# The expert scatter of a hybrid decoder step in two blocks of four pieces instead of four pairs

## The chip, the cores and the metric

The kernel runs on one core of one Trainium2 chip. The metric is the device time of one execution in microseconds (us); the time of a kernel is the median of its runs. Five engines work side by side: PE (matrix multiply, with its weight loader PEld), DVE (vector work), ACT (activations and copies), POOL and SP (here they issue transfers).

## The reference

One inference step of a two-layer decoder for 256 prompt tokens and 8 x 8 sample tokens, 320 tokens in all, in float32. Each layer has four recurrent token mixers and a channel mixer. In the second layer the channel mixer is a top-2-of-8 mixture of experts, and the change lies there:

```python
def swiglu(x, wg, wu, wd):
    return (jax.nn.silu(x @ wg) * (x @ wu)) @ wd

def moe_swiglu(x, w_router, wg, wu, wd):
    logits = (x @ w_router).astype(F32)
    top_v, top_i = lax.top_k(logits, TOP_K)
    top_w = jax.nn.softmax(top_v, axis=-1)
    combine = jnp.einsum('blk,blke->ble', top_w, jax.nn.one_hot(top_i, N_EXPERTS, dtype=F32)).astype(x.dtype)
    y = jnp.zeros_like(x)
    for e in range(N_EXPERTS):
        y = y + combine[..., e:e + 1] * swiglu(x, wg[e], wu[e], wd[e])
    return y
```

The model width is 1024, the hidden width of an expert 2816.

## The kernel before

The kernel is written engine by engine; each engine's program is a fixed list, and semaphores order them against each other. There is no scheduler: what stands first in an engine's code runs first.

The expert stage takes the eight experts one after the other. Each expert works on at most 96 of its tokens. `gather` (L1163) picks these tokens out of all 320 with a selection matrix on PE. Then come nine rounds, r = 0 to 8, over the hidden columns. A round is two calls of `half_round` (L1186, L1187), one for the gate and one for the up projection; each is 16 groups of four matmuls on 32-column strips of the array, 256 columns wide in rounds 0 to 5 and 192 in rounds 6 to 8. Between the two halves of round r stands `hid_turn` for round r - 1: two transposes of 128 x 128 (L1195, L1197). `down` (L1214, L1215) is the down projection, and it leaves the expert's 96 result rows in `yg`.

These rows have to be added to the residual `h`, which lies transposed, 8 tiles of 128 channels by 320 tokens. That is the scatter, and it is done while the next expert's rounds run. `sel_turn` in round 1 makes the turned, weighted selection (L1223), and ACT copies it out (L1705). Then come eight pieces: PE multiplies 128 columns of `yg` with the selection into one of two banks of Q2 (`scatter`, L1232), and DVE adds that bank to `h` (`add_y`, L2419). In float32 each piece is two matmuls. Two banks mean that piece t may not start before addition t - 2 is done:

```python
if t >= 2:
    pe.wait_ge(x["hadd"], e * KT + (c0 * KT + t - 1))
mmul(Q2[:, t % 2, 0:T], yg[0:CAP, t * 128:(t + 1) * 128], selt[0:CAP, :], start=True, stop=True).then_inc(x["scat"], 1)
```

The semaphore `scat` counts pieces, `hadd` additions. The pieces of expert e - 1 stand in the rounds of expert e, behind `hid_turn` and ahead of the second half-round. So they run for seven experts inside the loop; the last expert's eight pieces run in a row after the loop, with the same two banks. On DVE the additions stand ahead of the round's `product` (L2415), which multiplies gate and up and needs the second half-round. The expert weights, 35 slabs per expert, come through ten slots that SP fills (L484) as soon as PE has released one.

Of the kernel before, what the change touches and what calls it, by code (L numbers as in the profile page):

```python
# [128 lines left out]
def trunk_kernel(nc, xT, pT, cst_d, par_d, slabs, xslabs, wsm_d, wr_d, st_conv, st_gdn, st_hg, st_ssd, st_mlc, st_mln, st_mlm,  # L129
# [3 lines left out]
    with ctx:  # L133
# [3 lines left out]
        def sem(name):  # L137
            return ctx.enter_context(nc.semaphore(name))
# [201 lines left out]
        main = {n: sem("x_" + n) for n in X_NAMES}  # L340
# [238 lines left out]
        def _(pe):  # L579
# [69 lines left out]
            for l in range(DEPTH):  # L649
# [508 lines left out]
                def gather(x, e, c0, bank):  # L1158

                    pe.wait_ge(x["sel"], e + (c0 + 1))  # L1160
                    for k in range(KT):
                        for t, (t0, t1) in enumerate(TT):
                            last = mmul((Q0, Q1)[bank][:, k // 4, (k % 4) * CAP:(k % 4 + 1) * CAP],  # L1163
                                        utok[:, t, k * 128:(k + 1) * 128], sel[:, t, :], start=(t == 0), stop=(t == 2))
                    last.then_inc(x["xg_pe"], 1)
# [11 lines left out]
                def half_round(x, e, c0, r, up, bank):  # L1177

                    s, a = divmod(r, 3)
                    w = WID[s]  # L1180
                    wb = ready(x, e, c0, 8 * s + up)[:, 0:8 * w].rearrange("p (k c) -> p k c", k=KT)
                    wa = ready(x, e, c0, 8 * s + 2 + 2 * a + up)[:, 0:8 * w].rearrange("p (k c) -> p k c", k=KT)
                    out = (Q0, Q1)[bank][:, up, 0:w]
                    for k in range(KT):
                        for t in range(3):
                            mmul(out[TW * t:TW * t + TW, :], xg[:, k, TW * t:TW * t + TW], wa[:, k, :], start=(k == 0), stop=(k == KT - 1))  # L1186
                        last = mmul(out[3 * TW:, :], xg[:, k, TW * a:TW * a + TW], wb[:, k, :], start=(k == 0), stop=(k == KT - 1))  # L1187
                    last.then_inc(x["slab_done"], 2 if a == 2 else 1)

                def hid_turn(x, e, c0, r, bank):  # L1190

                    s, a = divmod(r, 3)
                    pe.wait_ge(x["hid"], e * RND + (c0 * RND + r + 1))
                    pe.wait_ge(x["hidt"], e * RND + (c0 * RND + r - 1))
                    nc.tensor.transpose(PJ[:, bank, 0:128], hidr[:, bank, 0:128], ID)  # L1195
                    w = 128 if s < 2 else 64
                    nc.tensor.transpose(PJ[0:w, bank, 128:256], hidr[:, bank, 128:128 + w], ID).then_inc(x["hidt_pe"], 1)  # L1197

                def down(x, e, c0, bank):

                    pe.wait_ge(x["hadd"], e * KT + c0 * KT)
                    pe.wait_ge(x["hidt"], e * RND + (c0 * RND + RND - 1))
                    Y = [Q2[:, 0, 0:256], Q2[:, 1, 0:256], (Q0, Q1)[bank][:, 0, 0:256]]
                    for d in range(FT // 2):
                        w = ready(x, e, c0, 8 * len(WID) + d).rearrange("p (r c) -> p r c", r=2)
                        for r in range(2):
                            f = 2 * d + r
                            if f == 18:
                                pe.wait_ge(x["hidt"], e * RND + (c0 * RND + RND))
                            for q in range(3):  # L1210
                                cols = slice(256 * q, 256 * q + 256)
                                first, end = f == 0, f == FT - 1
                                for t in range(3):
                                    mmul(Y[q][TW * t:TW * t + TW, :], hidT[:, f, TW * t:TW * t + TW], w[:, r, cols], start=first, stop=end)  # L1214
                                last = mmul(Y[q][3 * TW:, :], hidT[:, f, TW * q:TW * q + TW], w[:, r, 768:1024], start=first, stop=end)  # L1215
                        last.then_inc(x["slab_done"], 1)

                def sel_turn(x, e, c0):

                    pe.wait_ge(x["selw"], e + (c0 + 1))  # L1220
                    pe.wait_ge(x["yg"], e + (c0 + 1))
                    for t, (t0, t1) in enumerate(TT):
                        last = nc.tensor.transpose(Q2[0:CAP, 0, t0:t1], selw[0:t1 - t0, t, :], ID[0:t1 - t0, 0:t1 - t0])  # L1223
                    last.then_inc(x["selt_pe"], 1)

                def scatter(x, e, c0, t):

                    if t == 0:
                        pe.wait_ge(x["selt"], e + (c0 + 1))
# [3 lines that stand above are left out]
# [8 lines left out]
                def experts():  # L1241

                    gather(main, 0, 1, 0)
                    for e in range(NE):
                        for r in range(RND):
                            bank = (RND * e + r) % 2
                            if r == 0:
                                pe.wait_ge(main["xg"], e + 2)
                            if e and r == 1:
                                pe.wait_ge(main["yg"], e + 1)  # L1250
                            pe.wait_ge(main["hid"], e * RND + RND + r - 1)
                            half_round(main, e, 1, r, 0, bank)
                            if r:
                                hid_turn(main, e, 1, r - 1, 1 - bank)
                            if e and r == 1:
                                sel_turn(main, e - 1, 1)
                            if e and r and r % 2 == 0:
                                scatter(main, e - 1, 1, r - 2)
                                scatter(main, e - 1, 1, r - 1)
                            half_round(main, e, 1, r, 1, bank)  # L1260
                        if e < NE - 1:
                            pe.wait_ge(main["hid"], e * RND + RND + RND - 1)
                            gather(main, e + 1, 1, 1 - bank)
                        hid_turn(main, e, 1, RND - 1, bank)
                        down(main, e, 1, bank)
                    sel_turn(main, NE - 1, 1)
                    for t in range(KT):
                        scatter(main, NE - 1, 1, t)
# [21 lines left out]
                else:  # L1290
# [37 lines left out]

                    start(main)
                    experts()  # L1330
                    pe.wait_ge(*rt_dve.at(0, "flag"))
                    with pe.If(pe.value_load(flag[0:1, 0:1], min_val=0, max_val=1)):
# [444 lines left out]
        def _(dve):  # L1777
# [69 lines left out]
            for l in range(DEPTH):  # L1847
# [554 lines left out]
                def choose(out, i, x, name, weighted):  # L2402

                    for t, (t0, t1) in enumerate(TT):
                        last = v.tensor_scalar(out[:, t, :], IOTA[:, 0:CAP], RK[:, t, bass.ds(i, 1)],
                                               CB[:, t, bass.ds(i, 1)] if weighted else None, ALU.is_equal,
                                               *([ALU.mult] if weighted else []))
                    last.then_inc(x[name], 1)
# [8 lines left out]
                def add_y(x, e, c0, t):  # L2417
                    dve.wait_ge(x["scat"], e * KT + (c0 * KT + t + 1))
                    v.tensor_tensor(h[:, t, :], h[:, t, :], Q2[:, t % 2, 0:T], ALU.add).then_inc(x["hadd"], 1)  # L2419
# [7 lines left out]
                def experts():  # L2427
                    for e in range(NE):
                        if e < NE - 1:
                            dve.wait_ge(main["xg_pe"], e + 2)  # L2430
                            choose(sel, e + 1, main, "sel", False)
                        for r in range(RND):
                            if e and r and r % 2 == 0:
                                add_y(main, e - 1, 1, r - 2)
                                add_y(main, e - 1, 1, r - 1)
                            product(main, e, 1, r, (RND * e + r) % 2)
                            if r == 1:
                                dve.wait_ge(main["selt_pe"], e + 1)
                                choose(selw, e, main, "selw", True)
                    for t in range(KT):  # L2440
                        add_y(main, NE - 1, 1, t)
                    dve.wait_ge(main["hadd"], (NE + 1) * KT)
# [367 lines left out]
```

## Time and profile before

| | |
|---|---|
| three runs | 2243.43, 2246.13, 2248.64 us; median 2246.13 |
| profiled execution | 2243.63 us, of which the span from first to last instruction is 2241.5 us |
| busy | PE 2141.3 us (96%), PEld 1543.5 (69%), DVE 733.9 (33%), ACT 415.2 (19%), POOL 25.2 (1%) |
| chain that ended last | PE 91%, DVE 5%, ACT 2% |
| scatter matmuls, L1232 | 128 (64 pieces), 41.6 us busy |
| scatter additions, L2419 | 64, 486 ns each |

The busy time of an engine is the time in which at least one of its instructions runs. Matmuls overlap in the records, so the distance from one start to the next tells what a matmul costs, and the duration of one does not. The chain that ended last follows the work back from the last instruction. The page gives averages over stages; the expert stage lies between about 1381 and 2169 us of the span.

### The profile page before, as it was taken

To read this page: it belongs to the slowest core of one execution; us is meant where nothing else is said; L and a number is where in the kernel's file an instruction comes from. 1 tells how busy PE (TensorE), PEld (TensorE's weight loads), DVE (VectorE), ACT (ScalarE), POOL (GpSimd) and SP (SyncE) were. 2 spreads that over 40 slices of the span, in tenths; PEclk is the share of its full clock that TensorE was granted. 3 is DMA by queue.
4 is the path that set the end of the run, shared out by engine and by line. 5 is a ranking of instruction groups with operands and counts; after the bars stand their busy time and mean duration, and the time that the engine had idled before them with its cause. 6 is when DMAs were issued, how large, how long until landed. Compare 5 with 4: busy or idle time off the path is not lost.

```text
span 2241.5 us, 53356 instructions
## 1 busy us (share of the span) xinstructions
PE 2141.3 (96%) x24524; PEld 1543.5 (69%) x24524; DVE 733.9 (33%) x1610; ACT 415.2 (19%) x871; POOL 25.2 (1%) x49
## 2 busy tenths in 40 slices
PE   7998999999999998998999999999999999999987
PEld 4766667668999976666667666666676666666655
DVE  5343454434676444542454332000101010000113
ACT  2311442111000023212532112110111110110112
POOL 0000000000000000000000000000000000000000
PEclk9999999999999999999999999999999999999998
DMA  6222222233443443222223136989898989889850
GB/s 260 84 69 77 85 87 78 81 128 113 135 148 133 150 143 116 77 76 70 76 89 113 52 137 255 361 333 374 313 384 322 362 334 360 340 324 377 321 235 24
DMA packets 64326, 425.68 MB, mean 190 GB/s; under 512 B 7648, under 2 KB 9952, under 8 KB 20192
## 3 DMA queue, kind: packets, MB, share of 16 engines
q1 hardware_dynamic: 59936, 408.58, 49.3%
q0 software_dynamic: 3472, 12.89, 1.6%
q8 instruction: 196, 3.21, 0.6%
q10 hardware_dynamic: 688, 0.72, 0.1%
q14 instruction: 34, 0.28, 0.0%
HBM read 414.58 MB, written 7.58 MB: 188 GB/s over the span
## 4 chain that ended last, share of the span: by engine, by line
PE 91%; DVE 5%; ACT 2%; issue 1%; DMA 0%; DVEq 0%; SPq 0%; ACTq 0%
PE PJ L606 27%; PE Q L1186 17%; PE Q L1119 6%; PE Q L1214 5%; PE Q L1215 5%; PE PJ L1119 5%; PE Q L1187 4%; PE PJ L725 3%; PE Q L618 2%; PE Q L1163 2%; PE Q L1232 2%; PE Q L631 2%; PE Q L591 1%; PE PJ L1195 1%; PE Q L887 1%
## 5 line engine op out<-in xcount | busy, mean ns | idle before, releaser
L606 PE MATMUL PJ<-u,ring 128*128 128x320 f32 x2112 | 604.6, 441 | 17.6 <-issue 11.6
L606 PEld LDWEIGHTS PJ<-u,ring 128*128 128x128 f32 x2112 | 401.4, 193 | 193.2 <-issue 26.1
L1186 PE MATMUL Q<-ring,mix 128*32 128x256 f32 (+1 forms) x4224 | 290.2, 361 | 1.0 <-ACT mix L1670 0.9
L1187 PE MATMUL Q<-mix 128*32 128x256 f32 (+1 forms) x1344 | 281.1, 362 | 0.0
L1186 PEld LDWEIGHTS Q<-ring,mix 128*32 128x32 f32 x4224 | 169.6, 110 | 74.3 <-issue 9.4
L2415 DVE TENSOR_TENSOR mix<-mix,Q 128x256 f32<-128x256 f32 (+1 forms) x72 | 28.7, 399 | 576.1 <-PE Q L1187 350.8
L1187 PE MATMUL Q<-ring,mix 128*32 128x256 f32 (+1 forms) x960 | 197.6, 361 | 0.0
L1186 PE MATMUL Q<-mix 128*32 128x256 f32 (+1 forms) x2688 | 189.3, 363 | 0.0
L1187 PEld LDWEIGHTS Q<-mix 128*32 128x32 f32 x1344 | 142.8, 109 | 11.1
L1186 PEld LDWEIGHTS Q<-mix 128*32 128x32 f32 x2688 | 107.0, 109 | 59.9 <-issue 8.8
L1214 PE MATMUL Q<-mix 128*32 128x256 f32 x1728 | 129.6, 379 | 0.0
L1215 PE MATMUL Q<-mix 128*32 128x256 f32 x576 | 128.8, 378 | 0.0
L1187 PEld LDWEIGHTS Q<-ring,mix 128*32 128x32 f32 x960 | 104.2, 110 | 10.1
L1214 PE MATMUL Q<-ring,mix 128*32 128x256 f32 x1440 | 106.8, 379 | 0.0
L1215 PE MATMUL Q<-ring,mix 128*32 128x256 f32 x480 | 106.5, 379 | 0.0
L1676 ACT ACTIVATE mix<-Q 128x256 f32<-128x256 f32 (+1 forms) x72 | 26.3, 366 | 422.2 <-PE Q L1187 422.2
L725 PE MATMUL PJ<-BR,ring 128*128 128x320 f32 x256 | 85.5, 467 | 6.7 <-DVE mix L1915 6.7
L1214 PEld LDWEIGHTS Q<-mix 128*32 128x32 f32 x1728 | 70.5, 109 | 22.0 <-issue 1.6
L1215 PEld LDWEIGHTS Q<-mix 128*32 128x32 f32 x576 | 62.1, 109 | 25.7
L1477 ACT ACTIVATE mix<-PJ 128x320 f32<-128x320 f32 x76 | 33.2, 437 | 247.6 <-PE PJ L606 246.3
L725 PEld LDWEIGHTS PJ<-BR,ring 128*128 128x128 f32 x256 | 47.3, 198 | 41.6 <-issue 15.2
L1214 PEld LDWEIGHTS Q<-ring,mix 128*32 128x32 f32 x1440 | 59.7, 110 | 22.9
(459 smaller groups left out, 2764.6 us busy)
## 6 DMA issues: line engine op xcount, KB each, us to landing
ring<-in_slabs_dram SPq DMA_DIRECT2D x122, 1024.0 KB, 4.9
ring<-in_xslabs_dram SPq DMA_DIRECT2D x110, 1024.0 KB, 7.4
mix<-in_xslabs_dram SPq DMA_DIRECT2D x106, 1024.0 KB, 7.7
ring<-in_xslabs_dram SPq DMA_DIRECT2D x38, 768.0 KB, 5.8
mix<-in_xslabs_dram SPq DMA_DIRECT2D x26, 768.0 KB, 6.0
sts<-in_st_ssd_dram POOLq DMA_DIRECT2D x2, 1024.0 KB, 8.9
out_ssd_s_dram<-sts POOLq DMA_DIRECT2D x2, 1024.0 KB, 4.1
cst<-in_cst_dram SPq DMA_DIRECT2D x1, 1678.0 KB, 14.6
```

What stands on the lines that cost most here:

```text
L606: last = mmul(out, w[:, k - k0, j * 128:(j + 1) * 128], rhs[:, k, :], start=(start and k == k0), stop=(stop and k == k1 - 1))
L618: last = mmul(out[LN[i], q, tk(b)], lhs[LN[i], q, tk(b)], rhs[LN[i], q, tk(b)], start=True, stop=True)
L631: last = mmul(RAW_BANKS[j], slab(n)[:, kk, j * 128:(j + 1) * 128], scaled_h(k)[:, kk, :], start=(kk == 0), stop=(kk == KT - 1))
L725: last = mmul(PJ[:, prod_bank(i), 0:T], w[:, k_, t * 128:(t + 1) * 128], x[:, k_, :], start=(k_ == 0), stop=(k_ == 1))
L1119: last = mmul(out, lhs(j), rhs[:, j, :], start=(opens and first and j == 0), stop=(closes and end and j == j1 - j0 - 1))
L1163: last = mmul((Q0, Q1)[bank][:, k // 4, (k % 4) * CAP:(k % 4 + 1) * CAP], utok[:, t, k * 128:(k + 1) * 128], sel[:, t, :], start=(t == 0), ...
L1186: mmul(out[TW * t:TW * t + TW, :], xg[:, k, TW * t:TW * t + TW], wa[:, k, :], start=(k == 0), stop=(k == KT - 1))
L1187: last = mmul(out[3 * TW:, :], xg[:, k, TW * a:TW * a + TW], wb[:, k, :], start=(k == 0), stop=(k == KT - 1))
L1214: mmul(Y[q][TW * t:TW * t + TW, :], hidT[:, f, TW * t:TW * t + TW], w[:, r, cols], start=first, stop=end)
L1215: last = mmul(Y[q][3 * TW:, :], hidT[:, f, TW * q:TW * q + TW], w[:, r, 768:1024], start=first, stop=end)
L1232: mmul(Q2[:, t % 2, 0:T], yg[0:CAP, t * 128:(t + 1) * 128], selt[0:CAP, :], start=True, stop=True).then_inc(x["scat"], 1)
L1477: av(sg(m), PJ[:, i % 2 if i >= 32 else 0, 0:T], ACT.Sigmoid).then_inc(gat_act, 1)
```

## The change

The pieces stand in two rounds instead of four. Before, rounds 2, 4, 6 and 8 had two pieces each; now round 4 has pieces 0 to 3 and round 8 pieces 4 to 7. The additions on DVE are moved in the same way. Nothing else is changed.

```diff
--- before.py
+++ after.py
@@ -1254,9 +1254,9 @@
                                 hid_turn(main, e, 1, r - 1, 1 - bank)
                             if e and r == 1:
                                 sel_turn(main, e - 1, 1)
-                            if e and r and r % 2 == 0:
-                                scatter(main, e - 1, 1, r - 2)
-                                scatter(main, e - 1, 1, r - 1)
+                            if e and r in (4, 8):
+                                for t in range(r - 4, r):
+                                    scatter(main, e - 1, 1, t)
                             half_round(main, e, 1, r, 1, bank)
                         if e < NE - 1:
                             pe.wait_ge(main["hid"], e * RND + RND + RND - 1)
@@ -2430,9 +2430,9 @@
                             dve.wait_ge(main["xg_pe"], e + 2)
                             choose(sel, e + 1, main, "sel", False)
                         for r in range(RND):
-                            if e and r and r % 2 == 0:
-                                add_y(main, e - 1, 1, r - 2)
-                                add_y(main, e - 1, 1, r - 1)
+                            if e and r in (4, 8):
+                                for t in range(r - 4, r):
+                                    add_y(main, e - 1, 1, t)
                             product(main, e, 1, r, (RND * e + r) % 2)
                             if r == 1:
                                 dve.wait_ge(main["selt_pe"], e + 1)
```

PE in the middle of round 4 of expert 1, before: the transposes, then one pair, then the second half-round (names in brackets are the semaphores that a row waits for; a name written x2 stands for two pieces).

```order
L1186 MATMUL Q<-mix 32x256 x3
L1187 MATMUL Q<-ring,mix 32x256
L1195 MATMUL PJ<-cst,mix 128x128 [waits x_hidt,x_hid]
L1197 MATMUL PJ<-cst,mix 128x128
L1232 MATMUL Q<-mix 128x320 [waits x_hadd] x2
L1186 MATMUL Q<-ring,mix 32x256 [waits x_slab_in1,x_slab_in9]
L1186 MATMUL Q<-ring,mix 32x256 x2
L1187 MATMUL Q<-mix 32x256
```

The same place now.

```order
L1186 MATMUL Q<-mix 32x256 x3
L1187 MATMUL Q<-ring,mix 32x256
L1195 MATMUL PJ<-cst,mix 128x128 [waits x_hidt,x_hid]
L1197 MATMUL PJ<-cst,mix 128x128
L1232 MATMUL Q<-mix 128x320 [waits x_selt]
L1232 MATMUL Q<-mix 128x320
L1232 MATMUL Q<-mix 128x320 [waits x_hadd] x2
L1186 MATMUL Q<-ring,mix 32x256 [waits x_slab_in1,x_slab_in9]
L1186 MATMUL Q<-ring,mix 32x256 x2
L1187 MATMUL Q<-mix 32x256
```

Pieces 0 and 1, which wait for the selection (x_selt), came from round 2 and stand right ahead of pieces 2 and 3, which wait for additions (x_hadd).

DVE over the rounds of expert 1, from the one to the other (`-` before, `+` now).

```order
 L2405 TENSOR_SCALAR mix<-cst,mix 128x96 x2
-L2419 TENSOR_TENSOR h<-h,Q 128x320 [waits x_scat] x2
-L2415 TENSOR_TENSOR mix<-mix,Q 128x256 [waits x_hidt_pe,x_slab_done,x_silu] x2
-L2419 TENSOR_TENSOR h<-h,Q 128x320 [waits x_scat] x2
-L2415 TENSOR_TENSOR mix<-mix,Q 128x256 [waits x_hidt_pe,x_slab_done,x_silu] x2
-L2419 TENSOR_TENSOR h<-h,Q 128x320 [waits x_scat] x2
+L2415 TENSOR_TENSOR mix<-mix,Q 128x256 [waits x_hidt_pe,x_slab_done,x_silu] x2
+L2419 TENSOR_TENSOR h<-h,Q 128x320 [waits x_scat] x4
+L2415 TENSOR_TENSOR mix<-mix,Q 128x256 [waits x_hidt_pe,x_slab_done,x_silu] x2
 L2415 TENSOR_TENSOR mix<-mix,Q 128x192 [waits x_hidt_pe,x_slab_done,x_silu] x2
-L2419 TENSOR_TENSOR h<-h,Q 128x320 [waits x_scat] x2
+L2419 TENSOR_TENSOR h<-h,Q 128x320 [waits x_scat] x4
```

The additions of rounds 2 and 6 have moved behind two products each, to those of rounds 4 and 8.

## Rows read from the trace of the kernel before

**Rows 1.** The page: span, busy time by engine, and the chain that ended last.

```profile
span 2241.5 us, 53356 instructions
...
PE 2141.3 (96%) x24524; PEld 1543.5 (69%) x24524; DVE 733.9 (33%) x1610; ACT 415.2 (19%) x871; POOL 25.2 (1%) x49
...
PE 91%; DVE 5%; ACT 2%; issue 1%; DMA 0%; DVEq 0%; SPq 0%; ACTq 0%
```

**Rows 2.** Windows: busy us by engine, granted clock (1.00 full), DMA share, GB/s.

```profile
core 0: us, PE busy (x) PEld busy (x) DVE busy (x) ACT busy (x) POOL busy (x), PEclk, DMA share, GB/s
1481.00:2084.00 603.00, 602.91 (x10594) 396.79 (x10590) 52.39 (x135) 67.75 (x246) 0.00 (x0) 1.00 0.91 347
2169.00:2185.00 16.00, 7.82 (x28) 3.90 (x20) 4.47 (x10) 4.83 (x11) 0.00 (x0) 0.78 0.28 117
2174.60:2178.00 3.40, 3.40 (x7) 2.08 (x7) 1.39 (x4) 0.64 (x2) 0.00 (x0) 0.50 0.00 0
```

**Rows 3.** Waits from 1481 to 2144: us in total, times, longest (PE, then SP).

```profile
PE PJ L1195 <- DVE mix L2415: 0.5, 1, 0.5
...
SPq L484 <- PE Q L1187: 390.5, 124, 4.7
SPq L484 <- PE Q L1215: 183.9, 67, 7.7
```

**Rows 4.** Timeline of a pair, round 4, last expert: start, us, engine, line, operation.

```profile
2107.51 0.39 PE L1186 MATMUL Q<-ring,mix 128*32 128x256 f32 x3
...
2107.84 0.33 PE L1195 MATMUL PJ<-cst,mix 128*128 128x128 f32 x1
...
2108.01 0.27 PE L1197 MATMUL PJ<-cst,mix 128*128 128x128 f32 x1
...
2108.12 1.24 PE L1232 MATMUL Q<-mix 96*128 96x320 f32 x4
2108.86 1.02 DVE L2419 TENSOR_TENSOR h<-h,Q 128x320 f32<-128x320 f32 x2 [3.85 <-PE Q L1232]
...
2109.29 0.42 PE L1186 MATMUL Q<-ring,mix 128*32 128x256 f32 x3
```

**Rows 5.** Timeline of the same visit, cut so that single matmul starts show.

```profile
2108.39 0.70 PE L1232 MATMUL Q<-mix 96*128 96x320 f32 x2
...
2108.66 0.70 PE L1232 MATMUL Q<-mix 96*128 96x320 f32 x2
```

**Rows 6.** Timeline of PE in round 5, with transposes alone.

```profile
2116.02 0.39 PE L1186 MATMUL Q<-mix 128*32 128x256 f32 x3
...
2116.72 0.42 PE L1186 MATMUL Q<-mix 128*32 128x256 f32 x3
...
2116.96 0.39 PE L1186 MATMUL Q<-mix 128*32 128x256 f32 x3
...
2117.18 0.39 PE L1186 MATMUL Q<-mix 128*32 128x256 f32 x3
```

**Rows 7.** Timeline of the tail's eight pieces, cut in short windows.

```profile
2173.02 0.54 PE L1232 MATMUL Q<-mix 96*128 96x320 f32 x1 [0.52 <-ACT mix L1705]
...
2173.39 0.43 PE L1232 MATMUL Q<-mix 96*128 96x320 f32 x1
...
2173.86 1.03 DVE L2419 TENSOR_TENSOR h<-h,Q 128x320 f32<-128x320 f32 x2 [33.66 <-PE Q L1232]
2173.93 1.24 PE L1232 MATMUL Q<-mix 96*128 96x320 f32 x2
2174.41 0.19 PEld L1232 LDWEIGHTS Q<-mix 96*128 96x128 f32 x1 [0.55 <-DVE h L2419]
...
2174.96 0.74 PE L1232 MATMUL Q<-mix 96*128 96x320 f32 x1
...
2175.49 0.74 PE L1232 MATMUL Q<-mix 96*128 96x320 f32 x1
...
2178.41 0.30 PEld L1232 LDWEIGHTS Q<-mix 96*128 96x128 f32 x2 [0.45 <-DVE h L2419]
...
2179.10 0.54 PE L1232 MATMUL Q<-mix 96*128 96x320 f32 x1
...
2179.47 0.43 PE L1232 MATMUL Q<-mix 96*128 96x320 f32 x1
```

**Rows 8.** The line of the additions: duration ns min/median/max, first and last start.

```profile
L2419 DVE TENSOR_TENSOR h<-h,Q x64: 486/486/489, 1489.8 to 2179.9; 128x320 f32<-128x320 f32 x64
```

**Rows 9.** Timeline of PE: the last round's transposes of experts 1 and 2.

```profile
1542.00 0.27 PE L1195 MATMUL PJ<-cst,mix 128*128 128x128 f32 x1
...
1642.41 0.27 PE L1195 MATMUL PJ<-cst,mix 128*128 128x128 f32 x1
```

## The prediction

> **What bounds the kernel now.** I read the page first: PE is busy 96% of a span of 2241.5 us and the chain that ended last is 91% PE [rows 1]. A change that touches PE and DVE is therefore paid for on PE alone, and DVE matters only where PE waits for it. Next come the windows of the expert stage: over 603 us PE is busy 602.91 us at a granted clock of 1.00, DVE 52.39 us, and the DMA engines have a share of 0.91 [rows 2]. Such a share asks whether the weights are a second limit, so the waits of that stretch are next [rows 3]. PE waits 0.5 us in all, once, for DVE, and no DMA stands among what it waits for. The queue that loads the weights waits for PE instead, 390.5 us and 183.9 us, for slots that PE has not yet given back. So PE alone sets the end here. What PE gains or loses between two experts' weights reaches the end in full, and a stall of PE isn't taken up by a late slab.
>
> The timeline of a visit to the scatter shows what is moved [rows 4]. It is round 4 of the last expert. The first half-round's last group of 128*32 matmuls starts at 2107.51, the two transposes follow at 2107.84 and 2108.01, then four matmuls of L1232 from 2108.12, which are two pieces, since each piece of float32 is two matmuls. The second half-round opens at 2109.29. DVE adds the two pieces from 2108.86, in 1.02 us. No matmul of the visit waits: the bank that piece 2 overwrites was read by an addition two rounds earlier.
>
> **The work that is moved.** Inside a visit the matmuls start 0.27 us apart (2108.12, 2108.39, 2108.66 [rows 4, 5]) and the last, by the same step at 2108.93, is followed by the half-round 0.36 us later. A piece thus costs PE 2 x 0.27 = 0.54 us. The number of pieces (56 inside the loop, 7 experts by 8), of additions, transposes and loads stays the same, and so does all other work, so this term is 56 x 0.54 before and after: 0.
>
> **What two fewer visits save.** A change of shape on PE costs a little: from the last group to the transposes 0.33 us, where groups of a half-round start 0.22 us apart (2116.96 to 2117.18), so 0.11 us; and 0.36 - 0.27 = 0.09 us on the way back [rows 4, 6]. But the transposes stay in each round, in front of the place that the scatter leaves. A round with transposes alone takes 2116.72 - 2116.02 = 0.70 us from the last group to the next half-round, one with a pair 2109.29 - 2107.51 = 1.78 us. The difference of 1.08 us is just four matmuls of 0.27 us [rows 4, 6]. Nothing of the switch goes with the pair: 0.
>
> The row says that the transposes already pay for the change of shape. The Trainium skill, TensorEngine Tiling (Array Packing), section Key Properties, says that changing the tiling mode, and not just the tile, drains TensorE; read as a cost of each visit of its own, two visits fewer would save 14 x 0.20 = 2.8 us. The trace agrees with a drain at a change of shape, and not with one more for the scatter.
>
> **The wait that is added.** There are two banks for the pieces. Piece t may start when addition t - 2 has ended (L1231). In pairs that addition is two rounds old. In a block of four, pieces 2 and 3 need additions 0 and 1 of the same block. There are 2 blocks in each of 7 experts, so 14 blocks. The place in the trace where this already happens is the tail after the last expert, where eight pieces run in a row [rows 7]: addition 0 starts at 2173.86, and the weight load of piece 2 starts at 2174.41, after 0.55 us in which the loader waited for DVE. An addition takes 0.486 us [rows 8], so addition 0 ends at 2174.35 and the load follows 0.05 us later.
>
> I lay the block on the clock of the pair at 2108.12. Matmuls of pieces 0 and 1 start at 2108.12, 2108.39, 2108.66 and 2108.93. Addition 0 runs from 2108.86 to 2109.35, addition 1 up to 2109.88 (1.02 us for both). The load of piece 2 may start at 2109.35 + 0.05 = 2109.40. Its second matmul comes 0.37 us after the load, and not 0.27, because nothing hides the load: the tail shows 2173.02 to 2173.39, and 2179.10 to 2179.47 at the end of the chain [rows 7]. That gives 2109.77. Piece 3 could follow at 2110.04. It needs addition 1: its load may start at 2109.88 + 0.05 = 2109.93, and a load in the open puts its matmul off by 0.37 - 0.27 = 0.10 us, to 2110.03. So the second wait costs nothing, with a margin of 0.01 us. Piece 3's second matmul starts at 2110.31, the half-round at 2110.31 + 0.36 = 2110.67. With no wait it would have been 2109.29 + 4 x 0.27 = 2110.37. **The stall is 0.30 us a block, 14 x 0.30 = 4.2 us.**
>
> Cross-check in the tail: without a wait the fifth matmul would have come at 2173.93 + 0.27 = 2174.20; it came, with its load in the open, at 2174.41 + 0.11 = 2174.52. That is 0.32 us, and 14 times that is 4.5 us.
>
> In the tail the load stands where the wait ends, and its matmul lasts 0.54 us where a hidden one lasts 0.43. The Trainium skill, TensorE: Matmul & The Clock Gate, section Step-by-step: what each phase is for, says that PE pulls weight loads ahead of matmuls in flight. If the load of piece 2 were pulled ahead of its wait, 0.10 us a block would stay hidden and the sum would be 14 x 0.20 = 2.8 us. The tail's rows don't show it: the load waited too, so the sum stays at 4.2 us.
>
> **Bounds of that term.** Below: a first wait under 0.30 needs an addition that ends earlier, and all 64 take 486 to 489 ns [rows 8]; the lowest end is 0, if the work behind the block had to wait anyway. Above: both waits in full, 2 x 0.32 = 0.64 us a block, 9.0 us. I take 4.2, since the tail's first stall, at full clock, is the nearest row.
>
> **What else is moved.** DVE takes two additions fewer at rounds 2 and 6 and two more at 4 and 8. Its next task, the product of the round, needs the second half-round, which takes 16 groups of 0.22 us, 3.5 us, from the block's end, and in the narrow rounds 192/256 of that, 2.6 us. The last addition ends about 0.6 us after the half-round has opened. DVE is covered; if it weren't, each late product would hold up the next transposes. ACT, POOL and SP keep their order. The slots of weights are given back up to 1.08 us earlier after round 2 and 6, and some 0.3 us later after 4 and 8; SP waits up to 7.7 us for single slots [rows 3] and nobody waits for SP. The additions 0 to 3 and 4 to 7 still end before the down products ask for them. Cost 0.
>
> **The sum.** Against the profiled execution of 2243.63 us (span 2241.5 and 2.1 around it): 2247.8 us. The median of the runs is 2246.13, 2.5 above that execution, so the forecast for the median is 2246.13 + 4.2 = **2250.4 us**, 0.19% more.
>
> **Rivals.** *Both waits show.* The margin of piece 3 is 0.01 us, so whatever DVE is late goes straight into the sum, from the point where addition 1 ends after 2109.88 on that clock. For it: in the tail at full clock a piece comes every 2179.10 - 2178.41 = 0.69 us and not every 0.54 [rows 7], 0.15 us for each piece that waits. With 0.15 more, a block costs 0.45 us, 6.3 us in all: 2252.4; with both in full 2255.1. Against it: the sum above, in which 0.30 for two waiting pieces is just 2 x 0.15.
>
> *The fewer visits pay.* If a visit had its own change of shape, 14 x 0.20 = 2.8 us would come back: 4.2 - 2.8 = 1.4, 2247.5 us, not slower by anything that can be measured. The Trainium skill's sentence on the drain speaks for this rival. The 1.08 us between the two kinds of round speaks against it.
>
> *The gap is absorbed.* If PE were waiting behind the block for something else, the stall would cost nothing: 2246.1 us. Against it: 0.5 us of waits in 663 us.
>
> *The clock falls.* In the tail the granted clock is 0.50 from 2174.6 to 2178.0, right after the first waits of the chain, and pieces' matmuls then start 0.53 us apart (2174.96, 2175.49) [rows 2, 7]. The pitch is that of half the speed, the lower of the two levels, 1.2 GHz. If the same followed each block, with PE at half for 3.4 us, 14 x 1.7 = 24 us would come: 2274. Against it: before the tail PE had stood idle much of the time (7.82 us busy of 16), while the block lies between half-rounds that fill PE, and clock is 1.00 over the whole 603 us.
>
> **How the numbers follow.** Forecast (0.25 to 0.36 us a block) 0.66; both waits 0.17; fewer visits 0.07; absorbed 0.07; the clock 0.03. The range takes the ends of the wait, 2246.1 for nothing and 2255.1 for both in full: 2246 to 2255. This also covers the scatter of the runs (2243.43 to 2248.64, some 2.6 to either side) around the forecast. About 0.2%, 4.5 us, is what a measurement of this kernel can tell from no change, and the forecast of 4.2 lies just under that. So its 0.66 splits almost evenly, 0.35 within and 0.31 slower. Both waits and the clock are slower (0.20), with 0.02 lost to scatter; fewer visits and absorbed are within, 0.03 of them faster. Together: slower 0.49, same 0.48, faster 0.03.
>
> **What would show it.** In the changed profile the waits of PE's loader for DVE in the expert stage should rise from one to 14, each between the second and third piece; a visit with four pieces should take 1.78 + 1.08 + 0.30 = 3.16 us from the last group to the next half-round, and rounds 2 and 6 0.70 us. An expert should be 0.6 us longer, about 101.0 instead of 100.4 (1542.00 to 1642.41 [rows 9]). A visit of 2.86 us would refute the wait, one of 3.3 or more would mean that the second wait shows, and a clock under 1.00 between 1481 and 2144 us would make the whole sum wrong.

## The result and the profile after

The changed kernel takes 2252.97 us in the median of nine runs, the kernel before 2246.31 us in the median of ten; a tenth run of the changed kernel took 3233.89 us at a mean granted clock of 0.65 and, as a slow one, is compared with nothing. The ratio is 1.0032 with a 95% interval of 1.0022 to 1.0043, so the change costs 7.2 us (4.9 to 9.7). The time lies in the range, and the sign is that of the forecast. The size was forecast too small: 4.2 us is a little under the lower end of that interval.

The profiled execution has a span of 2249.9 us, 8.4 more than before. First the visit to the scatter in round 4 of the last expert, from the timeline of the changed kernel (start, us, engine, line, operation; in brackets the idle time before it and who ended it). It answers to [rows 4].

```profile
2113.16 0.39 PE L1186 MATMUL Q<-ring,mix 128*32 128x256 f32 x3
...
2113.49 0.33 PE L1195 MATMUL PJ<-cst,mix 128*128 128x128 f32 x1
...
2113.65 0.27 PE L1197 MATMUL PJ<-cst,mix 128*128 128x128 f32 x1
2113.66 0.84 PEld L1232 LDWEIGHTS Q<-mix 96*128 96x128 f32 x4
2113.76 2.63 PE L1232 MATMUL Q<-mix 96*128 96x320 f32 x8
...
2114.50 1.03 DVE L2419 TENSOR_TENSOR h<-h,Q 128x320 f32<-128x320 f32 x2 [3.86 <-PE Q L1232]
2115.05 0.30 PEld L1232 LDWEIGHTS Q<-mix 96*128 96x128 f32 x2 [0.55 <-DVE h L2419]
2115.58 0.30 PEld L1232 LDWEIGHTS Q<-mix 96*128 96x128 f32 x2 [0.24 <-DVE h L2419]
2115.89 1.03 DVE L2419 TENSOR_TENSOR h<-h,Q 128x320 f32<-128x320 f32 x2 [0.36 <-PE Q L1232]
...
2116.32 0.42 PE L1186 MATMUL Q<-ring,mix 128*32 128x256 f32 x3
```

From the last group (2113.16) to the next half-round (2116.32) are 3.16 us, the very number of the forecast. Addition 0 starts at 2114.50 and lasts 0.49; the loader of piece 2 waits 0.55 us for it and starts at 2115.05. The loader of piece 3 waits too, 0.24 us, but at 2115.58 it is early enough: its matmul isn't due before 2115.69 (0.11 later). Over the loop the waits of PE's loader read so (total us, times, longest):

```profile
PEld Q L1186 <- issue: 13.4, 51, 0.7
PEld Q L1232 <- DVE h L2419: 11.1, 28, 0.6
```

There are 28 waits, two in each of 14 blocks, with 11.1 us in all. This is not what the blocks cost. PE goes on with matmuls that it already has, and only 0.305 us a block are lost: an expert with no other disturbance takes 101.0 us and not 100.4, 0.61 us more for two blocks. 14 x 0.305 = 4.3 us.

The rest of the 8.4 us lies in other places. The transposes (L1195) mark the stage of the experts: the first and the last one of the loop (duration ns min/median/max, then first and last start). Before:

```profile
L1195 PE MATMUL PJ<-cst,mix x72: 272/328/332, 1384.8 to 2140.3; 128*128 128x128 f32 x72
```

After:

```profile
L1195 PE MATMUL PJ<-cst,mix x72: 272/328/332, 1387.0 to 2147.6; 128*128 128x128 f32 x72
```

So 2.2 us come ahead of the stage, where both kernels are the same, 5.1 us in it (760.6 against 755.5), and 1.1 us behind it. The 2.2 us go with the granted clock of PE around 205 to 235 us: a window of the kernel before, and of the changed one (busy us by engine, granted clock, DMA share, GB/s):

```profile
205.00:235.00 30.00, 25.28 (x255) 17.45 (x254) 10.07 (x17) 7.50 (x10) 1.24 (x2) 0.94 0.25 86
```

```profile
205.00:235.00 30.00, 25.29 (x245) 17.94 (x244) 9.25 (x16) 5.85 (x8) 1.24 (x2) 0.83 0.19 60
```

A clock of 0.83 in place of 0.94 means that PE stood longer at the lower of its two levels (1.2 GHz) there. It differs from one execution to the next: in a second profile of the changed kernel it is 0.77 and the stage begins at 1389.5, and the kernel with four banks, below, has 0.94 and begins at 1384.8. All ten profiles keep to this order: five at 0.94 begin the stage between 1384.7 and 1385.2, the one at 0.83 at 1387.0, four at 0.77 between 1389.0 and 1389.5. So this part is no evidence on the change. In the stage itself the clock is 1.00 in both kernels.

Of the 5.1 us inside the stage, 4.3 are the waits. What the other 0.8 us are is the matter of the experiments.

### The profile page after: what moved, and what is told of

Read it like the earlier page. It is cut to its first block, busy times and chain, and to the rows that moved or that the text cites. A ratio compares the mean times of both kernels' runs of the same rounds, so it can differ in the third digit from the quotient of the medians.

```text
span 2249.9 us, 53356 instructions
## 1 busy us (share of the span) xinstructions
PE 2148.3 (95%) x24524; PEld 1547.0 (69%) x24524; DVE 734.4 (33%) x1610; ACT 415.5 (18%) x871; POOL 25.3 (1%) x49
## 3 DMA queue, kind: packets, MB, share of 16 engines
q8 instruction: 196, 3.21, 0.6%
## 4 chain that ended last, share of the span: by engine, by line
PE 91%; DVE 5%; ACT 2%; issue 1%; DMA 0%; DVEq 0%; SPq 0%; ACTq 0%
PE PJ L606 27%; PE Q L1186 17%; PE Q L1119 6%; PE Q L1214 5%; PE Q L1215 5%; PE PJ L1119 5%; PE Q L1187 4%; PE PJ L725 3%; PE Q L618 2%; PE Q L1163 2%; PE Q L1232 2%; PE Q L631 2%; PE Q L591 1%; PE PJ L1195 1%; PE Q L887 1%
```

## The experiments

Theory: only the wait for the additions costs time. Rival: the longer blocks, the place in the round or the missing visits cost something by themselves. The stage is taken from the first to the last transpose of the loop, as above. "Rest" is what the stage has above 754.4 us and its waits, where 754.4 is the stage without waits and pauses (from the run with half loads, in which no pause is seen: 758.7 - 4.3); in brackets the part that lies outside expert 0, which has no pieces in any kernel. For "transposes between" the column of waits has all that its visits have above 2.86 us, 14 x 0.14. The stage and what follows from it come from one profile of each kernel, the ratio from all its runs.

| kernel | ratio (95%) | in us | stage | waits | rest |
|---|---|---|---|---|---|
| before | 1 | | 755.5 | 0 | 1.1 (0.6) |
| changed | 1.0032 (1.0022, 1.0043) | 7.2 | 760.6 | 4.3 | 1.9 (1.3) |
| changed, again | 1.0030 (1.0018, 1.0042) | 6.7 | 760.7 | 4.3 | 2.0 (1.5) |
| four banks | 1.0014 (1.0004, 1.0024) | 3.1 | 758.1 | 0 | 3.7 (2.4) |
| transposes between | 1.0017 (1.0006, 1.0028) | 3.8 | 759.3 | 2.0 | 2.9 (2.0) |
| one block of eight | 1.0048 (1.0035, 1.0061) | 10.8 | 763.2 | 6.4 | 2.4 (2.0) |
| blocks at 2 and 6 | 1.0035 (1.0022, 1.0048) | 7.9 | 762.0 | 4.3 | 3.3 (2.8) |
| pairs at 5 to 8 | 0.9996 (0.9987, 1.0005) | -0.9 | 756.6 | 0 | 2.2 (0.4) |
| pairs at 2 to 5 | 1.0010 (1.0001, 1.0020) | 2.2 | 757.2 | 0 | 2.8 (2.4) |
| half loads | 1.0009 (1.0000, 1.0018) | 2.0 | 758.7 | 4.3 | 0 |

**The wait taken away.** Four banks: pieces 2 and 3 use the pair of banks in which the last round's gate and up products stood.

```diff
-mmul(Q2[:, t % 2, 0:T], yg...)
+mmul(out[:, t % 2, 0:T], yg...)
...
+scatter(main, e - 1, 1, t, 4, Q2 if t % 4 < 2 else (Q0, Q1)[1 - bank])
...
+add_y(main, e - 1, 1, t, Q2 if t % 4 < 2 else (Q0, Q1)[1 - (RND * e + r) % 2])
```

Two more waits, ahead of round 5 and of the next expert's gather, keep the borrowed banks from being written before they are read; PE stands at neither of them in the profile.

> The blocks of four at rounds 4 and 8 stay, but pieces 2 and 3 of a block go to the two idle banks of the other half-round pair instead of back to Q2, so that no piece of a block waits for an addition. Theory (only the wait costs time): a visit takes 1.78 + 1.08 = 2.86 us and not 3.14, the loader of PE waits for no addition inside the loop, the stage from the first to the last transpose of the loop is back near 755.4 us (760.6 in the changed kernel), and the time is that of the kernel before, ratio 0.999 to 1.001. Rival (the longer blocks, the two missing visits or the changed program cost time by themselves): 1.0014 to 1.0032 stays, since 14 x 0.305 = 4.3 us explains only a part of the 7.7 us between the medians.

The visit of round 4 in the last expert, timeline of this kernel:

```profile
2108.86 0.39 PE L1186 MATMUL Q<-ring,mix 128*32 128x256 f32 x3
...
2109.47 2.31 PE L1232 MATMUL Q<-mix 96*128 96x320 f32 x8
...
2110.21 2.10 DVE L2423 TENSOR_TENSOR h<-h,Q 128x320 f32<-128x320 f32 x4 [3.86 <-PE Q L1232]
...
2111.72 0.42 PE L1186 MATMUL Q<-ring,mix 128*32 128x256 f32 x3
```

2111.72 - 2108.86 = 2.86 us: the eight matmuls run 0.27 us apart and the loader waits for no addition any more. The wait is thus worth 3.16 - 2.86 = 0.30 us a block, and its price is shown. But the kernel isn't level with the one before: 3.1 us remain, and the stage is 758.1 and not 755.5. So the theory "only the wait" fell here. (The 7.7 us between the medians that the expectation names are 6.7 with the nine runs above.) The rest of 3.7 us stands at a few places in the narrow rounds.

**A change of shape.** Pieces 0 and 1 ahead of the transposes, 2 and 3 behind.

```diff
 half_round(main, e, 1, r, 0, bank)
+if e and r in (4, 8):
+    for t in range(r - 4, r - 2):
+        scatter(main, e - 1, 1, t)
 if r:
     hid_turn(main, e, 1, r - 1, 1 - bank)
...
-    for t in range(r - 4, r):
+    for t in range(r - 2, r):
         scatter(main, e - 1, 1, t)
```

> The blocks stay at rounds 4 and 8 with two banks, but pieces 0 and 1 stand ahead of the round's two transposes and pieces 2 and 3 behind them. Theory (the wait): two transposes take 0.28 us of PE's time, so of the 0.305 us of a wait about 0.03 us is left; 14 x 0.03 = 0.4 us, ratio 1.000 to 1.001. Rival (each step from scatter to transposes is a change of shape that drains PE): one or two more changes a block at 0.1 to 0.2 us, 14 x 0.1 to 0.2 = 1.4 to 2.8 us on top, ratio 1.0008 to 1.0015.

Timeline of the same visit:

```profile
2114.21 0.39 PE L1186 MATMUL Q<-ring,mix 128*32 128x256 f32 x3
...
2114.54 0.84 PEld L1232 LDWEIGHTS Q<-mix 96*128 96x128 f32 x4 [0.41 <-issue]
...
2114.54 1.34 PE L1232 MATMUL Q<-mix 96*128 96x320 f32 x4
...
2115.39 1.02 DVE L2422 TENSOR_TENSOR h<-h,Q 128x320 f32<-128x320 f32 x2 [3.68 <-PE Q L1232]
...
2115.72 0.28 PE L1195 MATMUL PJ<-cst,mix 128*128 128x128 f32 x1
...
2115.84 0.27 PE L1197 MATMUL PJ<-cst,mix 128*128 128x128 f32 x1
2115.93 0.30 PEld L1232 LDWEIGHTS Q<-mix 96*128 96x128 f32 x2
2115.95 1.33 PE L1232 MATMUL Q<-mix 96*128 96x320 f32 x4
...
2117.20 0.42 PE L1186 MATMUL Q<-ring,mix 128*32 128x256 f32 x3
```

The visit takes 2117.20 - 2114.21 = 2.99 us: 0.17 less than the changed kernel and 0.13 more than without a wait. The starts of the single matmuls say what the 0.13 are. Coming straight from the groups, the first load of the scatter is in the open (load and matmul both at 2114.54), and the second matmul follows at 2114.92, 0.37 us later and not 0.27: 0.10 us. The transposes, now with their first load hidden, are 0.12 us apart and not 0.16: 0.05 us back. And addition 0 ends at 2115.39 + 0.49 = 2115.88, so the load of piece 2 can't start before 2115.93 and is in the open; the second matmul of piece 2 comes at 2116.30, 0.09 us late. So the transposes hide about 0.2 of the 0.305 us of the wait.

The rival's mechanism isn't what shows: from the last matmul of pieces 0 and 1 to the first transpose are 0.27 us (2115.45 to 2115.72), the step of the scatter itself, so that going from scatter to transposes costs nothing. What costs is who comes first behind the 128*32 groups; in the kernels before and after it is always the transposes. The Trainium skill, TensorEngine Tiling (Array Packing), section Key Properties, says that a change of tiling mode drains TensorE. The trace agrees for the step from the groups to what comes next, 0.33 us (2114.21 to 2114.54) where groups are 0.22 us apart. The ratio, 1.0017, lies above the ranges of both sides; in the stage, 2.0 us are the visits, and 2.9 us are of the rest that the kernel with four banks has too (3.7).

**The dose.** All eight pieces in one block.

```diff
-if e and r in (4, 8):
-    for t in range(r - 4, r):
+if e and r == 8:
+    for t in range(KT):
```

> All eight pieces stand in one block at round 8. Theory (the wait): in a row of eight there are three pairs that wait, 3 x 0.305 = 0.92 us for each of 7 experts, 6.4 us in the stage against 4.3 with two blocks; ratio to the kernel before 1.003 to 1.004, 2.1 us above the changed kernel. Rival (the number of visits or of changes of shape is what costs): one visit fewer a expert than in the changed kernel, so the time moves the other way or not at all.

Timeline of the loader in the last expert's block:

```profile
2145.15 0.30 PEld L1232 LDWEIGHTS Q<-mix 96*128 96x128 f32 x2 [0.55 <-DVE h L2419]
2145.69 0.30 PEld L1232 LDWEIGHTS Q<-mix 96*128 96x128 f32 x2 [0.24 <-DVE h L2419]
2146.54 0.30 PEld L1232 LDWEIGHTS Q<-mix 96*128 96x128 f32 x2 [0.55 <-DVE h L2419]
2147.08 0.30 PEld L1232 LDWEIGHTS Q<-mix 96*128 96x128 f32 x2 [0.24 <-DVE h L2419]
```

Each two pieces repeat the pattern of 0.55 and 0.24 us, 1.39 us apart (2145.15 to 2146.54) where 4 x 0.27 = 1.08 would do: 0.305 us again. With three such waits for each of 7 experts, 6.4 us, the stage is 2.6 us longer than that of the changed kernel (2.1 expected), and the ratio, 1.0048, is higher than the 1.003 to 1.004 expected. Fewer visits brought nothing back.

**The place.** The two blocks at rounds 2 and 6 (`r in (2, 6)`, pieces `range(r - 2, r + 2)`).

> The two blocks of four stand at rounds 2 and 6 instead of 4 and 8. Theory (the wait): the same 14 waits of 0.305 us, 4.3 us in the stage, ratio 1.002 to 1.003, visits of 3.14 and 3.09 us. A side question: the changed kernel has two stalls of 0.5 to 0.7 us in the narrow round 7 (experts 4 and 5), the kernel before one; if they come from narrow rounds that run without scatter pieces between them, there should be none in round 7 here, and rather some later; if they fall by chance, one or two stand anywhere. Rival (place in the round decides, not the wait): the ratio leaves 1.002 to 1.003.

The ratio of 1.0035 lies above what was expected, as the rival asked. The 14 waits aren't the reason: visits take 3.15 to 3.18 us at round 2 and 3.10 to 3.13 at round 6 from matmul group to matmul group, as in the changed kernel (3.16 to 3.21 at round 4, 3.10 to 3.12 at round 8 where no pause falls into one). The rest is, 3.3 us and not 1.9. The pauses moved: none where the changed kernel had its two (experts 4 and 5, round 8; the expectation called it round 7), and the longest, 1.46 us, in round 8 of expert 7, two rounds behind the block at round 6.

**What the pauses are.** In the changed kernel, round 8 of expert 4 (timeline of PE):

```profile
1836.07 0.34 PE L1186 MATMUL Q<-ring,mix 128*32 128x192 f32 x3
1836.13 0.32 PE L1187 MATMUL Q<-mix 128*32 128x192 f32 x1
1836.24 0.33 PE L1186 MATMUL Q<-ring,mix 128*32 128x192 f32 x1
1836.92 0.36 PE L1186 MATMUL Q<-ring,mix 128*32 128x192 f32 x3 [0.35 <-issue]
1836.93 0.35 PE L1187 MATMUL Q<-mix 128*32 128x192 f32 x1
```

The matmuls of a group have no wait between them, yet the second comes 0.68 us after the first. "Issue" means that the profile shows nothing PE waited for. The view of transfers, from 1834.5 to 1835.6 us of the same execution, has one read on the queue of instructions (packets, MB, share):

```profile
q8 instruction: 1, 0.02, 5.5%
```

From there to the end of the pause it has none. That is the pattern of all 28 steps of over 0.25 us between two matmuls of the half-rounds, in the nine traces that have any: a read of 16 KB of instructions ended 1.2 to 1.6 us before PE went on, while such reads come some 7 us apart. They all stand in the narrow rounds, 7 and 8 above all, where a group of four matmuls and four loads takes 0.16 us and not 0.22, and instructions are used up fastest. The new theory: there PE sometimes waits for its instructions, and pieces between the half-rounds, which take 0.27 us for two instructions, let the reads catch up.

Four pairs without a wait, at rounds 5 to 8 (`r >= 5`, `range(2 * r - 10, 2 * r - 8)`):

> Four pairs as before, but at rounds 5, 6, 7 and 8: no piece waits for an addition (each is a round old), and every narrow round (6 to 8) has a pair. Theory 1 (waits of 0.305 us, and beside them pauses of PE in the narrow rounds, which end 1.2 to 1.6 us after a block of 16 KB of instructions has been read, because narrow rounds without pieces use up instructions fastest): no wait, and no pause or at most 0.3 us in all inside the seven experts with pieces; stage 754.7 to 755.2 us from the first to the last transpose of the loop, against 755.4 in the kernel before; ratio 0.9985 to 1.001. Rival (the rest of 3 us that the kernel with four banks still had comes from any changed program): ratio 1.001 to 1.002.

The same at rounds 2 to 5 (`2 <= r <= 5`, `range(2 * r - 4, 2 * r - 2)`):

> Four pairs at rounds 2, 3, 4 and 5, none in the narrow rounds 6 to 8; again no piece waits. Theory 1 (late instructions in narrow rounds without pieces): pauses of 1.5 to 3.5 us in all in the narrow rounds, stage 756.2 to 758.2 us, ratio 1.0005 to 1.002. Rival (the pauses come from the blocks of four, or by chance): as with the pairs at 5 to 8, 0 to 0.6 us of pauses, the same time as there.

The stage of the pairs at 5 to 8, of the pairs at 2 to 5, and the longest pause of the latter:

```profile
L1195 PE MATMUL PJ<-cst,mix x72: 272/328/332, 1385.2 to 2141.8; 128*128 128x128 f32 x72
```

```profile
L1195 PE MATMUL PJ<-cst,mix x72: 272/328/333, 1385.2 to 2142.4; 128*128 128x128 f32 x72
```

```profile
1934.80 0.64 PE L1186 MATMUL Q<-mix 128*32 128x192 f32 x5
1936.15 0.35 PE L1186 MATMUL Q<-mix 128*32 128x192 f32 x2 [0.70 <-issue]
```

Where pieces stand in all narrow rounds, experts 1 to 7 have 0.4 us of pauses together (at most 0.3 expected); where none do, 2.4 us. Expert 0, which has no pieces in either, has 1.8 and 0.4 us; the stages, 756.6 and 757.2, mix that in, and 756.6 is above what was expected for the pairs at 5 to 8. Between their ratios, 0.9996 and 1.0010, lie 3 us, but the intervals overlap. So the place of the pieces fits the theory, in one profile each, and isn't shown. Against it speaks that with the pairs at 2 to 5 the whole 2.4 us stand in experts 5 and 6; the other five take as long as the quiet experts of the kernel before, within 0.04 us, though their narrow rounds have no pieces either. A rival that no run tests: moved pieces also shift the place in PE's list at which a read falls due, and so the rounds that meet a late one.

The changed kernel with half the weight traffic. It leaves out half of the weights, so it doesn't compute what the reference does. The edit is in the loads alone:

```diff
-sp.dma_start(xslot(X_SLOT[n])[:, 0:xwide(i)], xsrc(e, i))...
+half = slice(0, xwide(i) // 2)
+sp.dma_start(xslot(X_SLOT[n])[:, half], xsrc(e, i)[:, half])...
```

> The changed kernel (blocks of four at rounds 4 and 8), but each slab of expert weights is loaded only in its first half of columns; the other half of the slot keeps what was there. The instructions of all engines but the loads' sizes are the same. Theory 1, first form (instruction blocks come late because weight transfers fill the DMA engines): with half the weight traffic the pauses of 0.4 to 0.7 us in the narrow rounds go, the 14 waits of 0.305 us stay; stage 759.0 us or a little under, instead of 760.6. Second form (PE's own rate of using up instructions against a fixed time of a fetch): the pauses stay at 1 to 1.5 us.

The windows of the changed kernel and of this one over the same 603 us:

```profile
1481.00:2084.00 603.00, 602.01 (x10514) 392.95 (x10510) 52.03 (x134) 67.49 (x245) 0.00 (x0) 1.00 0.90 344
```

```profile
1481.00:2084.00 603.00, 602.50 (x10543) 393.90 (x10546) 52.46 (x135) 67.45 (x245) 0.00 (x0) 1.00 0.53 174
```

The DMA share falls from 0.90 to 0.53, and there is not one pause left. Between the transposes of rounds 7 and 8 of expert 4, where the changed kernel needed 6.42 us, are now 5.74 us:

```profile
1831.29 0.33 PE L1195 MATMUL PJ<-cst,mix 128*128 128x128 f32 x1
...
1837.71 0.33 PE L1195 MATMUL PJ<-cst,mix 128*128 128x128 f32 x1
```

```profile
1828.44 0.33 PE L1196 MATMUL PJ<-cst,mix 128*128 128x128 f32 x1
...
1834.18 0.33 PE L1196 MATMUL PJ<-cst,mix 128*128 128x128 f32 x1
```

The waits stay as they were. So the pauses need the full weight traffic: the first form of the expectation holds, with 758.7 us for an expected 759.0. (The runs, 2.0 us above the kernel before with an interval of 0.0 to 4.0, allow for the stage's 3.2.) No slab was late in either kernel.

The two traces also show what is late. In the stage there is one read of instructions for every 255 matmuls and weight loads of PE (median), and it takes 0.96 us in the median in both. But with the full traffic the reads begin later in PE's list, which is the same in both kernels: by 47 matmuls and loads in the median, some 1.3 us. The reads ahead of the changed kernel's three pauses begin 134 to 156 later, 2.8 to 3.6 us. Nine others that are 100 or more late have no pause behind them, so a late read is not enough by itself. How the weight transfers hold back the start of a read isn't shown.

**The changed kernel again**, with no edit:

> The changed kernel once more, beside the others on one chip. Theory 1: 14 waits of 0.305 us (4.3 us) and 0.7 to 2 us of pauses in the narrow rounds, stage 759.5 to 761 us; ratio 1.002 to 1.003, 4 to 6 us above the pairs at rounds 5 to 8. Rival (the waits are only half of it): 7 us or more above the pairs at 5 to 8 with a stage under 761 us.

The stage is 760.7 us, 4.3 of it waits and 2.0 pauses, as in the first profile. Against the pairs at 5 to 8 the median is 7.8 us higher (2253.52 to 2245.74), which is the rival's number and not the theory's 4 to 6. The stages account for 4.1 of it; at equal granted clock, by the fit at the end of the next section, the difference is 6.0 us, give or take 0.7.

## Why the prediction was right, and where it was short

- *PE alone sets the end in the stage; a stall is not taken up by a late slab.* Right. The 0.305 us of each block are found in full in the stage.
- *The wait, 0.30 us a block, 14 blocks.* Right to the hundredth: 3.16 us forecast and measured for the visit, 3.16 - 2.86 = 0.30 with the wait removed. The dose agrees: three waits an expert lengthen it by 0.92 us (101.32 against 100.40). The expert came out at 101.0 us (1544.90 to 1645.93 by the transposes that answer to [rows 9]). Piece 3 loses nothing, though its margin is 0.01 us; that it fell on this side is partly luck.
- *Waits of the loader rise from one to 14.* Wrong: 28 for the scatter. The second wait is there in the records and costs nothing, so their total of 11.1 us would have misled.
- *Two fewer visits save nothing.* Right for the change of shape: rounds 2 and 6 without pieces take 0.69 to 0.72 and 0.64 to 0.66 us, 1.07 to 1.08 less than with a pair, which is four matmuls of 0.27.
- *The load is not pulled ahead of its wait.* Right: it starts 0.06 us after addition 0 has ended (2114.50 + 0.49 = 2114.99, load at 2115.05), with a sum of 4.3 and not 2.8 us.
- *What else is moved: cost 0.* This is the step that failed. It followed DVE and the weight slots, and took the order of pieces among the half-rounds for free as long as nothing waits. By the theory of the pauses, which fits but isn't shown in this part, a pair in round 6 had a use: it slowed PE's demand for instructions in the narrow rounds. Pauses outside expert 0 rise from 0.6 to 1.3 and 1.5 us, and to 2.4 us in the kernel with blocks and no waits. The sum should have been 4.3 + 0.8 = 5.1 us. The trace of before had the sign of it: expert 4's stretch from the transposes of round 7 to those of round 8 took 6.3 us, where the others take 5.7 to 5.8:

```profile
1827.90 0.33 PE L1195 MATMUL PJ<-cst,mix 128*128 128x128 f32 x1
...
1834.21 0.33 PE L1195 MATMUL PJ<-cst,mix 128*128 128x128 f32 x1
```

- *Absorbed, both waits in full, the clock falls in the block.* None happened: no gap was absorbed, the second wait was free, the clock in the stage is 1.00. (The 7.82 us of 16 that the prediction cites on the clock reach past the tail; ahead of it, from 2169 to 2173, PE is busy 0.96 us of 4, so the argument stands.)
- What stays open: the ratio gives 7.2 us (4.9 to 9.7), the stage 5.1. The 2 us between them lie inside the interval. The profile has 3.3 us outside the stage. The part ahead of it moves with the granted clock from execution to execution, and the runs, each listed with its mean clock, let this be estimated: in straight-line fits, one over the changed kernel with the first four experiments and one over the other four, a mean that is 0.001 lower goes with 1.9 to 2.0 us more, and at equal clock the changed kernel is 6.1 us above the kernel before and its repeat 5.8 (give or take 0.5 and 0.6). This is nearer to the stage's 5.1. The mean clock itself is 0.984 both over the 47 runs of kernels with waits and over the 84 of those without, so the runs give no sign that the waits move it. Behind the stage the ten profiles have 101.2 to 103.5 us, the kernel before the least of all; no run here shows that the change has a part in it.

## What to carry to other kernels

When work is gathered into fewer, longer blocks, count the buffers that it turns over: with two banks the third piece waits for the first one's reader, and the price per block can be laid out row by row from any place where the same chain already runs. Read the lost time off the engine that waits (start to start), not off the sum of its waits. And before small work is taken out of a stretch of short instructions beside heavy transfers, look there for pauses with no releaser: what looks like an interruption may be what lets the instructions arrive.

## What the runs showed of the hardware

PE can pause for up to 1.5 us with nothing that the profile calls a wait, in stretches where it uses 8 instructions in 0.16 us while the DMA engines are 0.9 busy. All 28 such steps of over 0.25 us ended 1.2 to 1.6 us after a read of 16 KB on the instruction queue had ended. At a DMA share of 0.53 there were none, and the reads, as long as before (0.96 us), began 47 matmuls and weight loads earlier in PE's list (medians). Going straight from 128*32 groups to the 96*128 scatter leaves its first weight load in the open, 0.10 us.
